# A planned two-layer encoder kernel: chained VectorE pairs become separate steps, and every stage's order is planned anew

## The edit

The steps `cv`, `i2`, `a2` and `y` of VectorE, which issued 4, 2, 2 and 2 dependent instructions one behind the other, become 4, 2, 2 and 2 steps of one instruction each, with the part as a last key (`i2:0,0,0,3,0` is the multiply, `i2:0,0,0,3,1` the scan). The instructions, their operands and shapes stay the same. All waits on these steps name the part that they need. Two waits are added: the small copy at the head of `cv` waits for the convolution two channels before, and `m4` of layer 1 waits for the output projection of the tile before. Then the lists of all stages and all five engines are written anew; other steps than those four keep their contents. Table loads are still put in by the compiler. The core of the diff, with the lists of stage A and the heads of some lists of stages M7 and F:

```diff
@@ -36,7 +36,7 @@
     "sxc": 1, "shf": 1, "sya": 1, "sh": 1, "lxm": 2, "lhf": 1, "lya": 1, "lx": 1, "sxl": 0, "lw": 2, "lht": 1, "so": 0, "ct": 1,
 }
 
-PARTS = {"zc": 3, "cv": 4, "r": 2, "gt": 2, "i2": 2, "a2": 2, "y": 2, "pA": 2, "pv": 2, "p1": 2, "p2": 2, "pF": 2,
+PARTS = {"zc": 3, "r": 2, "gt": 2, "pA": 2, "pv": 2, "p1": 2, "p2": 2, "pF": 2,
          "kp": 16, "kw": 2, "kb": 4, "ld": 7, "le": 2, "id": 3, "c0": 2}
...
@@ -365,7 +365,7 @@
         if kind in ("z", "v", "u", "ga", "g", "gb", "op"):
             return self.at({"z": "zc", "v": "gv", "u": "gu", "ga": "tg", "g": "gg", "gb": "tb", "op": "oa"}[kind], *key)
         if kind == "gm":
-            return self.at("a2", *key, part=1)
+            return self.at("a2", *key, 0)
         if kind == "fi":
             return self.at("f1" if key[3] == 0 else "f2", *key[:3])
         if kind == "fo":
...
@@ -975,49 +975,53 @@
                 "p (k t) -> p k t", k=KC)).then_inc(sem(st), 1)
 
         elif kind == "cv":
-            l, j, c = key
+            l, j, c, n = key
             zb, x, cols = P.zbuf(l, j, c), P.xm(l, l, j, c), P.cols[l]
-            tap, lo = (3, 0) if l == 0 else (0, TT)
-            if l == 0:
-                q.wait_ge(*(at("zc", 0, j - 1, c) if j else at("z0")))
-                if j == 0:
-                    q.wait_ge(*at("hz", 0))
-            else:
-                q.wait_ge(*(at("zc", 1, j + 1, c) if j < NT - 1 else at("zl")))
-            e.tensor_copy(out=zb[:, lo:lo + 3], in_=P.halo(l, j)[:, c, :]).then_inc(sem(st), 1)
-            q.wait_ge(*at("zc", l, j, c, part=2))
-            n = 1
-            for k in range(4):
-                if k != tap:
-                    q.wait_ge(*at(*st, part=n))
-                    e.scalar_tensor_tensor(out=x, in0=zb[:, k:k + TT], scalar=cols[:, k * 8 + c:k * 8 + c + 1], in1=x,
-                                           op0=mult, op1=add).then_inc(sem(st), 1)
-                    n += 1
+            if n == 0:
+                lo = 0 if l == 0 else TT
+                if l == 0:
+                    q.wait_ge(*(at("zc", 0, j - 1, c) if j else at("z0")))
+                    if j == 0:
+                        q.wait_ge(*at("hz", 0))
+                else:
+                    q.wait_ge(*(at("zc", 1, j + 1, c) if j < NT - 1 else at("zl")))
+                before_zb = (8 * j + c - 2) if l == 0 else c - 2
+                if before_zb >= 0:
+                    q.wait_ge(*at("cv", l, before_zb // 8 if l == 0 else j, before_zb % 8, 3))
+                e.tensor_copy(out=zb[:, lo:lo + 3], in_=P.halo(l, j)[:, c, :]).then_inc(sem(st), 1)
+            else:
+                k = n - 1 if l == 0 else n
+                q.wait_ge(*at("zc", l, j, c, part=2))
+                q.wait_ge(*at("cv", l, j, c, n - 1))
+                e.scalar_tensor_tensor(out=x, in0=zb[:, k:k + TT], scalar=cols[:, k * 8 + c:k * 8 + c + 1], in1=x,
+                                       op0=mult, op1=add).then_inc(sem(st), 1)
 
         elif kind == "i1":
             l, d, j, c = key
             ib = P.ibof(l, d, j)[:, c, :]
             q.wait_ge(*at("gt", l, d, j, c))
             if l == d:
-                q.wait_ge(*at("cv", l, j, c))
+                q.wait_ge(*at("cv", l, j, c, 3))
             e.scalar_tensor_tensor(out=ib, in0=ib, scalar=1.0, in1=P.xm(l, d, j, c), op0=add, op1=mult).then_inc(sem(st), 1)
 
         elif kind == "i2":
-            l, d, j, c = key
+            l, d, j, c, n = key
             ib, ra = P.ibof(l, d, j), P.ra
+            if n == 0:
+                q.wait_ge(*at("i1", l, d, j, c))
+                q.wait_ge(*at("sr", l, d, j, c // 4))
+                e.tensor_mul(out=ib[:, c, :], in0=ib[:, c, :], in1=P.xm(l, d, j, c)).then_inc(sem(st), 1)
+                continue
             first = (l, d, j) in ((0, 0, 0), (0, 1, NT - 1), (1, 1, NT - 1), (1, 0, 0))
-            n = TT - 1 if (l, d, j) == (1, 1, NT - 1) else TT
-            q.wait_ge(*at("i1", l, d, j, c))
-            q.wait_ge(*at("sr", l, d, j, c // 4))
-            e.tensor_mul(out=ib[:, c, :], in0=ib[:, c, :], in1=P.xm(l, d, j, c)).then_inc(sem(st), 1)
-            flow = (lambda t: t[:, c, 0:n]) if d == 0 else (lambda t: t[:, c, 0:n][:, ::-1])
+            w = TT - 1 if (l, d, j) == (1, 1, NT - 1) else TT
+            flow = (lambda t: t[:, c, 0:w]) if d == 0 else (lambda t: t[:, c, 0:w][:, ::-1])
             if first:
                 start = 0.0
             else:
                 prev = (l, d, j - 1 if d == 0 else j + 1)
                 q.wait_ge(*at("car", *prev))
                 start = P.carr[RECS.index(prev) % 2][:, c:c + 1]
-            q.wait_ge(*at(*st, part=1))
+            q.wait_ge(*at("i2", l, d, j, c, 0))
             e.tensor_tensor_scan(out=flow(ib), data0=flow(ra), data1=flow(ib), initial=start,
                                  op0=mult, op1=add).then_inc(sem(st), 1)
 
@@ -1047,17 +1051,20 @@
             e.scalar_tensor_tensor(out=gu, in0=th, scalar=1.0, in1=gu, op0=add, op1=mult).then_inc(sem(st), 1)
 
         elif kind == "a2":
-            l, j, c = key
+            l, j, c, n = key
             gu, th = (P.guth(l, j, c, t) for t in range(2))
-            q.wait_ge(*at("gm", l, j, c))
-            q.wait_ge(*at("kb", l, c // 4))
             q.wait_ge(*at("a1", l, j, c))
-            e.scalar_tensor_tensor(
-                out=th.rearrange("p (s q) -> p s q", s=NS), in0=P.psum(("gm", *key)).rearrange("p (s q) -> p s q", s=NS),
-                scalar=P.cols[l][:, 88 + c:89 + c], in1=P.BS[l][:, c:c + 1, :].to_broadcast([128, NS, 128]),
-                op0=mult, op1=add).then_inc(sem(st), 1)
-            q.wait_ge(*at(*st, part=1))
-            e.tensor_mul(out=gu, in0=gu, in1=th).then_inc(sem(st), 1)
+            if n == 0:
+                q.wait_ge(*at("gm", l, j, c))
+                q.wait_ge(*at("kb", l, c // 4))
+                e.scalar_tensor_tensor(
+                    out=th.rearrange("p (s q) -> p s q", s=NS),
+                    in0=P.psum(("gm", l, j, c)).rearrange("p (s q) -> p s q", s=NS),
+                    scalar=P.cols[l][:, 88 + c:89 + c], in1=P.BS[l][:, c:c + 1, :].to_broadcast([128, NS, 128]),
+                    op0=mult, op1=add).then_inc(sem(st), 1)
+            else:
+                q.wait_ge(*at("a2", l, j, c, 0))
+                e.tensor_mul(out=gu, in0=gu, in1=th).then_inc(sem(st), 1)
 
         elif kind == "m1":
             gu, th = (P.pair(*key, t) for t in range(2))
@@ -1086,6 +1093,8 @@
             q.wait_ge(*at("lya", *key))
             if l == 0 and j == NT - 1:
                 q.wait_ge(*at("v", 0, j, 3, 1))
+            elif l == 1 and j > 0:
+                q.wait_ge(*at("op", 1, j - 1, 3, 1))
             elif l == 0:
                 q.wait_ge(*at("op", 0, j + 1, 3, 1))
                 if j == NT - 2:
@@ -1097,14 +1106,16 @@
 
         elif kind == "y":
 
-            l, j, c = key
+            l, j, c, n = key
             gu, th = (P.guth(l, j, c, t) for t in range(2))
-            q.wait_ge(*at("a2", *key))
-            q.wait_ge(*at("m1", *key))
-            q.wait_ge(*at("i2", 0, 0, j, c))
-            e.tensor_mul(out=th, in0=P.ib[:, c, :], in1=P.pair(l, j, c, 0)).then_inc(sem(st), 1)
-            q.wait_ge(*at(*st, part=1))
-            e.tensor_add(out=gu, in0=gu, in1=th).then_inc(sem(st), 1)
+            q.wait_ge(*at("a2", l, j, c, 1))
+            if n == 0:
+                q.wait_ge(*at("m1", l, j, c))
+                q.wait_ge(*at("i2", 0, 0, j, c, 1))
+                e.tensor_mul(out=th, in0=P.ib[:, c, :], in1=P.pair(l, j, c, 0)).then_inc(sem(st), 1)
+            else:
+                q.wait_ge(*at("y", l, j, c, 0))
+                e.tensor_add(out=gu, in0=gu, in1=th).then_inc(sem(st), 1)
 
         elif kind in ("oa", "fr"):
             if kind == "oa":
...
 ORDER = {
...
     "P": {
...
         "pool": """
-z0 id wr0:zx,0 c0 wr0:zx,1 wr0:zx,2 wr0:zx,3 wr0:v,0 wr0:v,1 wg:0,0,0 wg:0,0,1 pA:0,0 ct:A,0,0 ct:A,0,1 pA:0,1
-pA:0,2 ct:A,0,2 ct:A,0,3 ct:A,0,4 ct:A,0,5 on:0,0 pA:0,3 wr0:u,0 pA:1,0 wr0:ga,0 pA:1,1 wr0:u,1 wr0:ga,1
-ct:A,0,6 wr0:u,2 wr0:ga,2 ct:A,0,7 wr0:u,3 on:0,1""",
+id wr0:zx,0 wr0:zx,1 wr0:zx,2 wr0:zx,3 c0 z0 wr0:v,0 wr0:v,1 wg:0,0,0 pA:0,0 wg:0,0,1 wr0:u,0 ct:A,0,0 ct:A,0,1
+ct:A,0,2 pA:0,1 on:0,0 ct:A,0,3 ct:A,0,4 wr0:ga,0 pA:0,2 pA:0,3 ct:A,0,5 pA:1,0 wr0:u,1 pA:1,1 ct:A,0,6 wr0:ga,1
+wr0:u,2 on:0,1 wr0:ga,2 ct:A,0,7 wr0:u,3""",
...
     "A": {
         "pe": """
-r:0,0,0,0 tA:1,0 v:0,0,0,0 v:0,0,0,1 v:0,0,1,0 v:0,0,1,1 tA:1,1 v:0,0,2,0 r:0,0,0,1 tA:1,2 r:0,0,0,2 v:0,0,2,1
-r:0,0,0,3 tA:1,3 v:0,0,3,0 r:0,0,0,4 v:0,0,3,1 r:0,0,0,5 g:0,0,0 g:0,0,1 gb:0,0,0 r:0,0,0,6 gb:0,0,1 u:0,0,0
-ga:0,0,0 u:0,0,1 ga:0,0,1 r:0,0,0,7 gm:0,0,0 gm:0,0,1 g:0,0,2 g:0,0,3 tE:1 gb:0,0,2 gb:0,0,3 u:0,0,2 ga:0,0,2
-u:0,0,3 ga:0,0,3 gm:0,0,2 z:0,1,0 z:0,1,1 gm:0,0,3 g:0,0,4 g:0,0,5 gb:0,0,4 gb:0,0,5 u:0,0,4 ga:0,0,4 u:0,0,5
-ga:0,0,5 z:0,1,2 z:0,1,3 z:0,1,4 gm:0,0,4 gm:0,0,5 g:0,0,6 g:0,0,7 gb:0,0,6 gb:0,0,7 u:0,0,6 ga:0,0,6 u:0,0,7
```

(75 more changed lines are left out.)

949 lines of the change are left out of this document (493 added, 456 removed).

## The computation

```python
D_MODEL = 1024; BATCH = 8; SEQ = 4096; DEPTH = 2; CHUNK = 128; D_FF = 2816
for l in range(DEPTH):
    h = _rmsnorm(x, norm1_g[l])
    z = h @ w_in[l]                       # [u | v | lru_x | lru_gate | gate_A | gate_B], 6 x 1024 columns
    # y_a: gelu(u) * (w_s mixed over chunks of 128 positions of layernorm(gelu(v)) + b_s)
    y_a = _gmlp_branch(z[..., :c0], z[..., c0:c1], ...)
    # y_b: 4-tap conv of lru_x, then a forward and a backward gated recurrence, times gelu(lru_gate)
    y_b = _rglru_branch(z[..., c1:c2], z[..., c2:c3], ...)
    merged = sigmoid(z[..., c3:c4]) * y_a + sigmoid(z[..., c4:]) * y_b
    x = x + merged @ w_out[l]
    h = _rmsnorm(x, norm2_g[l])
    gu = h @ w_ffn_in[l]
    ff = silu(gu[..., :D_FF]) * gu[..., D_FF:]
    x = x + ff @ w_ffn_out[l]
return _rmsnorm(x, final_g)

# one direction of the recurrence, per channel over the sequence
r = sigmoid(blockdiag(x32, w_r) + b_r); i = sigmoid(blockdiag(x32, w_i) + b_i)
a = exp(-8 r softplus(-lam)); b = sqrt(1 - a^2) * (i * x32); h[t] = a[t] * h[t-1] + b[t]
```

## Where the time went without the edit

| | |
|---|---|
| time, three executions | 3893.83, 3917.54, 4280.25 us (median 3917.54) |
| profiled execution: span of the slowest core | 3905.5 us (cores 3861.0 to 3905.5) |
| TensorE busy | 3666.5 us (94%), 17826 matmuls |
| VectorE busy | 2516.2 us (64%) |
| ScalarE busy | 2166.4 us (55%) |
| GpSimd busy | 344.0 us (9%) |
| chain that ended last, by engine | PE 65%, DVE 9%, issue 8%, ACT 8%, DMA 7% |
| mean granted TensorE clock of the cores | 0.979 to 0.982 |
| HBM | 240 GB/s over the span |

### One profiled run, no edit

One profiled execution on the slowest core, in us unless ns is written; L12 is line 12 of the kernel. 1 busy time (PEld: TensorE's weight loads), 2 busy tenths in 40 slices (PEclk: granted clock), 3 DMA queues, 4 the chain that ended last, 5 costly groups with the idle time before them and its releaser, 6 DMA issues.

```text
span 3905.5 us, 61289 instructions; the slowest of 8 cores (3861.0 to 3905.5 us)
## 1 busy us (share of the span) xinstructions
PE 3666.5 (94%) x17826; PEld 1673.6 (43%) x17826; DVE 2516.2 (64%) x3690; ACT 2166.4 (55%) x3247; POOL 344.0 (9%) x594
## 2 busy tenths in 40 slices
...
GB/s 177 161 162 162 164 163 165 149 182 234 199 254 212 240 261 240 266 233 268 231 260 236 260 223 203 185 221 212 239 205 246 209 207 223 223 231 201 198 174 115
DMA packets 365587, 819.40 MB, mean 210 GB/s; under 512 B 37760, under 2 KB 145488, under 8 KB 359376
## 3 DMA queue, kind: packets, MB, share of 16 engines
...
HBM read 739.88 MB, written 197.14 MB: 240 GB/s over the span
## 4 chain that ended last, share of the span: by engine, by line
PE 65%; DVE 9%; issue 8%; ACT 8%; DMA 7%; SPq 1%; another core or an unknown queue 1%; POOL 1%; DVEq 0%; ACTq 0%; POOLq 0%
PE pfall L485 41%; PE pfall L639 15%; PE pfall L611 4%; DVE xm L993 2%; PE pfall L565 2%; PE pfall L551 2%; DMA YA<-guth 1%; ACT xm L846 1%; PE pfall L620 1%; SPq L1392 1%; DVE ib L1012 1%; DMA wr<-WB 1%; ACT ra L824 1%; DMA xr<-x 1%
## 5 line engine op out<-in xcount | busy, mean ns | idle before, releaser
L485 PE MATMUL pfall<-hTa,wr 128*128 128x512 bf16 x2816 | 623.6, 380 | 12.3 <-DVE ff L1155 5.4
L639 PE MATMUL pfall<-wr,ff 128*128 128x512 bf16 x2816 | 616.8, 380 | 13.5 <-DVE ff L1155 13.5
L485 PE MATMUL pfall<-hTb,wr 128*128 128x512 bf16 x2816 | 619.5, 380 | 5.1 <-ACT hTb L910 2.9
L639 PEld LDWEIGHTS pfall<-wr,ff 128*128 128x128 bf16 x2816 | 275.4, 98 | 346.6 <-issue 19.7
L485 PEld LDWEIGHTS pfall<-hTa,wr 128*128 128x128 bf16 x2816 | 274.0, 98 | 347.6 <-issue 25.6
L485 PEld LDWEIGHTS pfall<-hTb,wr 128*128 128x128 bf16 x2816 | 275.5, 98 | 339.1 <-issue 8.8
L485 PE MATMUL pfall<-h,wr 128*128 128x512 bf16 x1664 | 375.7, 383 | 10.8 <-ACT gu L884 5.3
L1146 DVE SCALAR_TENSOR_TENSOR sgf<-sgf,pfall 128x512 f32<-128x512 f32 x176 | 120.5, 686 | 301.7 <-ACT sgf L926 301.7
L1021 DVE TENSOR_TENSOR_SCAN ib<-ra,car,ib 128x512 f32<-128x512 f32 x224 | 287.5, 1284 | 23.7 <-DVE ib L1012 0.5
L926 ACT ACTIVATE sgf<-pfall 128x512 f32<-128x512 f32 x176 | 103.8, 595 | 298.3 <-PE pfall L485 287.2
L485 PE MATMUL pfall<-hT,wra 128*128 128x512 bf16 x1024 | 235.1, 384 | 19.2 <-DMA wra<-WB 11.8
...
## 6 DMA issues: line engine op xcount, KB each, us to landing
...
ya<-YA SPq DMA_DIRECT2D x128, 256.0 KB, 6.5
...
```

The costliest lines, as they stand in the source:

```text
L485: ins = e.matmul(out, lhsT=w(k), rhs=h[:, k, lo:lo + TT], start=(k == 0), stop=(k == KC - 1))
L639: ins = e.matmul(P.psum(first), lhsT=P.ff[f][:, s * 128:(s + 1) * 128], rhs=w[:, f - 4 * ch, :], start=(f == 0), stop=(f == FC - 1))
```

## Expected

TensorE was taken as the bound, 3666.5 of 3905.5 us busy. Hand-over (6 to 8 us), start (5) and scattered idle time (13 to 25), against table loads and finer interleaving, summed to about 20 us less: 3886 us, range 3835 to 3945.

## On the chip

Run time went up by 7.2%.

The changed kernel takes 4182.70 and 4189.98 us, against 3893.83 to 3917.54 us for the kernel before on the same chip: a ratio of 1.0723 with a 95% interval of 1.0676 to 1.0771, some 275 us slower. Executions of either kernel in which one die ran at a visibly lower granted clock are left out of every comparison here. The prediction was 3886 us, range 3835 to 3945.

The account below looks back on a forecast made before the run.

Parts of the forecast that it names:

- TensorE bounds the kernel: Whole kernel: TensorE is busy 3666.5 of 3905.5 us, so any reordering can remove at most 239 us of idle time.
- Splitting removes little directly: VectorE's chained pairs: all 224 scans have only 23.7 us idle ahead; splitting's worth is letting other instructions stand between.
- The hand-over between the first two passes: Wait of 22.3 us for merged rows needed by the output projection, between first and second pass: 6 to 8 us back.
- the start: First 100 us, where inputs and weights arrive with 46 us idle: perhaps 5 us back from earlier weight casts.
- A tenth to a fifth of the scattered idle time: Remaining 130 us or so of TensorE idle time scattered over the kernel: a tenth to a fifth returns, 13 to 25 us.
- The last pass has nothing left: Where the last pass runs, TensorE is busy 250 us in 250 us, so no idle time is left to remove.
- ScalarE's table loads in the first pass: One exponential isolated between Gelus: two more 1.28 us loads per tile, 13 us over five tiles, perhaps a third reaching TensorE.
- Slower would come from lists that fit the real durations worse: First two passes: TensorE idle share from about 4% to 7% adds 70 us, 3975 us; slower by over 2%: chance 0.06.

## Looking back

### Why the prediction was wrong

**Outcome and main cause.** The kernel became 7.2% slower [6.8, 7.7] because of the new orders of whole steps: TensorE, which ran nearly without a pause before, now reaches steps whose weights, rows or PSUM bank are not ready, several times in each tile. Its idle time rose from 239 to 449 us with the same 17826 matmuls, its busy time from 3666.5 to 3731.7 us. The greatest part, 122 of 275 us, arose in the five repeated middle tiles: 201.5 to 226.0 us each. With nothing but that stage's five lists new the kernel was 3.4% slower (4030 to 4046 us), and 2.5% slower (3994 and 3998 us) with that stage's new lists on the compute engines alone.

**TensorE bounds the kernel, so at most 239 us can be won.** Right, and it was read one way only. The rows that limit the gain also show how little the order could bear: a stage in which TensorE is busy 984.51 of 1008 us, or 800 of 800, has no gap in which a step that comes late is forgiven. An almost full engine bounds a reordering's gain and does not bound its loss. The forecast took the 239 us as the size of what was at stake.

**Splitting removes little directly.** Right. The kernel with the parts as steps of their own and the orders of before kept measured a ratio of 1.0016 [0.9978, 1.0054], with the idle time ahead of VectorE's scans at 23.7 us as before. That idle time fell to 2.0 us with the new orders, on an engine busy 59% of the span. With the new orders and the parts joined again it was 24.1 us and the kernel 1% slower still (ratio 1.0834): the pulled-apart parts help, by 1%, a kernel that is 7% worse for other reasons.

**The hand-over between the first two passes gives 6 to 8 us, the start 5 us.** The gain on that one wait was sized nearly rightly and was then taken by another: in the first tile of the second pass TensorE waits 16.6 us for the merged rows instead of 22.3, and 12.6 us for a PSUM bank that ScalarE has to empty (`guth`), which it did not wait for before. The tile takes 185.3 us, 5 less than before, and a wait of 10.9 us for VectorE's `ff` ahead of the feed-forward's second half is gone. TensorE's two longest waits in that tile of the kernel after:

```profile
PE pfall L611 <- DVE mT L1105: 16.6, 5, 7.6
PE pfall L611 <- ACT guth L878: 12.6, 1, 12.6
```

The start went the other way: the first tile takes 199.6 us instead of 189.3, with 29.7 us of waiting for weights (`wra`) in it where there were 8.2.

**A tenth to a fifth of the scattered idle time comes back, 13 to 25 us.** This is the step that failed. The scattered idle time is what the order decides, and nothing in the rows said that the new one would leave less of it. In the repeated tiles it went from 43 to 190 us: 23 to 110 in the five middle tiles, 20 to 56 in those of the first pass, none to about 24 in last-pass tiles 2 to 6. Over the whole kernel two thirds of the rise stand ahead of matmuls whose weights landed last: 20.6 us in 16 waits before, 157.5 us in 67 after.

**The last pass has nothing left.** True as a statement of gain, false as a reason to leave the pass out of the sum. Its repeated tiles run without a gap before, and after the change TensorE waits in them for the normalised rows (`hb2a`): 13.7 us over tiles 2 to 6, of some 24 us of new idle time. All of it stands ahead of the third transpose, `t2:1,0,2`. The old list has 13 steps of projections, those of the output included, between that transpose and the last matmul step for the rows it needs (`op:1,0,2,1`), the new one 8. No run changed that distance alone. With the longer busy time the five tiles lose 30 us.

**ScalarE's table loads in the first pass cost 13 us, a third of it on TensorE.** The count was right: 10 loads instead of 8 in each of the five repeated tiles, and 14 more in the whole kernel (227 to 241), 18 us of an engine that is busy 52% of the time. The price was too high, if anything. With the new lists of the compute engines and SyncE's old one, first-pass tiles 2 to 5 take 97.0 us each where they took 96.5, so the whole new order of those engines, with its loads, costs about half a microsecond a tile there. The Trainium skill, page "ScalarE: Activation LUTs", section "What ACT_TABLE_LOAD costs", gives 1283 ns for the load itself, and every load in these traces has that length.

**Slower would come from lists that fit the real durations worse: idle share from about 4 to 7% in the first two passes, 3975 us.** More idle time from lists that fit worse was named, and it is what happened; its size and its chance (0.06) were the error. In the middle tiles the idle share went from 2.3% (23 of 1008 us) to 9.7% (110 of 1130), and in first-pass tiles 1 to 5 from 4.1 to 10.5%.

**A term that no step had: the clock.** Idle time was priced at its own length. In the middle tiles the 4882 matmuls also ran 35 us longer, 1019.86 us instead of 984.51, at a granted clock of 0.96 instead of 1.00; in the first 35 us of one such tile, where waits of the output projection stand, the kernel before issues 183 matmuls at 1.00 and the kernel after 130 at 0.90. These windows of before and after:

```profile
1477.00:1512.00 35.00, 34.45 (x183) 16.19 (x181) 21.73 (x35) 20.71 (x40) 3.24 (x7) 1.00 0.98 257
```

```profile
1606.00:1641.00 35.00, 28.13 (x130) 12.50 (x128) 15.37 (x25) 12.91 (x25) 5.89 (x9) 0.90 1.04 242
```

So a quarter of the loss (65 of 275 us) is TensorE's busy time. The Trainium skill, page "TensorE: Matmul & The Clock Gate", section "A second HAM failure mode: psum-queue depth-cycling", describes a kernel whose frequent micro-idles between groups of matmuls make the gate go up and down at a cost in throughput. By that section a list with more short stalls pays twice, and the trace agrees in the first and second pass, where idle time and granted clock got worse together. In the last pass the idle share went from 0 to 2.9% at a granted clock of 1.00. That the stalls lower the clock is argued from this: no run changed one without the other.

**How the transfers and the compute lists share it.** SyncE issues every transfer in the order of its list and stands at each until its data or slot is free. Its waits for the branch outputs that it has to store grew, as the views of before and after show:

```profile
SPq L95 <- DVE guthm L1060: 221.3, 47, 14.9
```

```profile
SPq L95 <- DVE guthm L1067: 308.3, 43, 35.3
```

A load behind such a wait is late however early its slot came free: on average over the 864 weight loads 9.8 us instead of 5.6, for layer 0's feed-forward chunks in the five middle tiles 22.2 instead of 13.4. An example is chunk 10, for which TensorE waits 15.4 us over the five tiles. In the new list four transfers that wait for VectorE's or ScalarE's results, or for buffers that these still read, come between it and chunk 9, and it goes out 23.6 us after its slot is free instead of 8.0:

```diff
 (SyncE, stage M)
-... sxc:1,1,1 sya:1,1,5 lw:0,fi,0,5 ... lw:0,fi,0,9 lw:0,fi,0,10 lw:0,fi,0,11 lw:0,fi,0,12 sya:1,1,6 ...
+... lw:0,fi,0,8 lhf:0,-1,0 lw:0,fi,0,9 sya:1,1,5 lxm:0,1,-1,0 lhf:0,-1,1 lya:0,-1,0 lw:0,fi,0,10 ...
```

Yet this is not the main part. Old compute orders with SyncE's new lists in the repeated tiles of the first two passes took 3985.6 and 3996.4 us, 2.3% over the kernel before; new compute orders with SyncE's old lists there still took 4117.7 and 4130.9 us, 5.6% over, with SyncE's new lists left in all other stages. In the first pass the old list of SyncE brings a tile back to 96 to 98 us (103 in the first), so most of what those tiles lost comes back with that list. In the middle tiles the old list leaves 221 to 226 us a tile and changes what TensorE waits for. And when transfers were sorted by the time at which they could start, a weight load going out 2.0 us after its slot is free, the new compute orders still took 4149 to 4167 us, and the old ones 3995.

**What stays open.** Which of the four compute engines' lists starts the loss in the middle tiles was not tried. The last pass's 30 us and the stages between the repeated ones were not divided between SyncE and the compute engines. What a SyncE list fitted to the new compute orders would give is open too, since sorting by readiness cost the old orders 2.4%.
